# Separate buffers for convolution kernel pieces, four staging buffers for gate tiles, reordered loads and earlier weight casts in an encoder layer

## The diff under test

The eight Kall pieces get a buffer each (in VA0, the value buffer of the passes before, which is free by then) and one common semaphore. The gate copies go round four zas buffers; two of these lie where wps is loaded to, so the load of wps moves behind the last load of szr. The first two za loads are issued ahead of the four szr loads. The casts are issued at earlier scan steps, and every 4 or 5 steps where it was 5 or 6. The number of instructions, the bytes moved and the arithmetic stay the same.

```diff
--- before.py
+++ after.py
@@ -275,7 +275,7 @@
     M.SCG = [sb("SCG%d" % i, SCAN + 2304 * i, [128, 4, 9, 16], F32) for i in range(2)]
     M.CT = sb("CT", SCAN + 4608, [128, 2, 32, 16], F32)
     M.BBk = sb("BBk", SCAN + 5120, [128, 2, 32, 16], BF16)
-    M.Kall = [sb("Kall%d" % i, TMP + 1920 * i, [16, 4, 15, 16], BF16) for i in range(2)]
+    M.Kall = [sb("Kall%d" % i, VA0 + 1920 * i, [16, 4, 15, 16], BF16) for i in range(8)]
     M.Dm = sb("Dm", TMP + 4096, [16, 32, 16], F32)
     M.Ktmp = [sb("Ktmp%d" % i, TMP + 6144 + 256 * i, [16, 4, 16], F32) for i in range(2)]
 
@@ -285,7 +285,7 @@
     M.wza = sb("wza", WA_, [128, 8, 512], BF16)
     M.wps = sb("wps", TMP, [128, 4, 1024], BF16)
     M.szr = sb("szr", TMP + 8192, [128, L], BF16)
-    M.zas = [sb("zas%d" % i, TMP + 8192 + 2048 * i, [128, 512], F32) for i in range(2)]
+    M.zas = [sb("zas%d" % i, TMP + a, [128, 512], F32) for i, a in enumerate((0, 2048, 8192, 10240))]
     M.zal = [sb("zal%d" % i, a, [128, 512], F32) for i, a in enumerate(
         [PT_, PT_ + 2048] + [SCAN + 2048 * i for i in range(4)] + [QK0 + 12288, QK0 + 14336])]
     M.Ysb = sb("Ysb", QK1, [128, 8, 512], BF16)
@@ -434,32 +434,6 @@
             if hp < 3:
                 load_WA(hp + 1)
 
-        Y.wait_ge(S("pq"), 64)
-        Y.wait_ge(S("v_mm"), 16)
-        Y.dma_start(out=M.wza[:], in_=wza_d).then_inc(S("d_wza"), 16)
-        Y.wait_ge(S("tr"), 64)
-        Y.wait_ge(S("pv"), 48)
-        Y.wait_ge(S("d_ut"), 16)
-        Y.dma_start(out=M.UTr[:].rearrange("p g c -> p (g c)"), in_=ut_d).then_inc(S("d_ssm"), 16)
-        for u in range(8):
-            Y.wait_ge(S("kall"), u + 1)
-            Y.dma_start(out=kall_d[:, 8 * (u // 2) + u % 2:8 * (u // 2) + 8:2], in_=M.Kall[u % 2][:]).then_inc(S("d_kall%d" % (u % 2)), 16)
-        Y.wait_ge(S("d_kall0"), 64)
-        Y.wait_ge(S("d_kall1"), 64)
-        for t in range(8):
-            Y.dma_start(out=M.Wt[16 * t:16 * t + 16].rearrange("p g (t h) -> p g t h", t=8),
-                        in_=kall_d[:, :, 7 - t:15 - t, :]).then_inc(S("d_ssm"), 16)
-        Y.wait_ge(S("c_late"), 128)
-        for nm, t, src in (("wglu", M.wglu, wglu_d), ("wps", M.wps, wps_d)):
-            Y.dma_start(out=t[:], in_=src).then_inc(S("d_" + nm), 16)
-        for i, n in enumerate((96, 80, 80)):
-            Y.wait_ge(S("d_szb%d" % i), n)
-        for i in range(2):
-            Y.wait_ge(S("d_zas%d" % i), 128)
-        for v in range(4):
-            if v:
-                Y.wait_ge(S("hbz"), v)
-            Y.dma_start(out=M.szr[:], in_=szb_d[v]).then_inc(S("d_szr"), 16)
         def load_za(n):
             if n < 2:
                 Y.wait_ge(S("pv"), 64)
@@ -471,7 +445,32 @@
                 Y.wait_ge(S("y_mm"), 16)
             Y.dma_start(out=M.zal[ZAL[n]][:], in_=za_d[n]).then_inc(S("d_zal%d" % (n % 2) if n < 10 else "d_zall"), 16)
 
-        for n in range(16):
+        Y.wait_ge(S("pq"), 64)
+        Y.wait_ge(S("v_mm"), 16)
+        Y.dma_start(out=M.wza[:], in_=wza_d).then_inc(S("d_wza"), 16)
+        Y.wait_ge(S("tr"), 64)
+        Y.wait_ge(S("pv"), 48)
+        Y.wait_ge(S("d_ut"), 16)
+        Y.dma_start(out=M.UTr[:].rearrange("p g c -> p (g c)"), in_=ut_d).then_inc(S("d_ssm"), 16)
+        for u in range(8):
+            Y.wait_ge(S("kall"), u + 1)
+            Y.dma_start(out=kall_d[:, 8 * (u // 2) + u % 2:8 * (u // 2) + 8:2], in_=M.Kall[u][:]).then_inc(S("d_kall"), 16)
+        Y.wait_ge(S("d_kall"), 128)
+        for t in range(8):
+            Y.dma_start(out=M.Wt[16 * t:16 * t + 16].rearrange("p g (t h) -> p g t h", t=8),
+                        in_=kall_d[:, :, 7 - t:15 - t, :]).then_inc(S("d_ssm"), 16)
+        Y.wait_ge(S("c_late"), 128)
+        Y.dma_start(out=M.wglu[:], in_=wglu_d).then_inc(S("d_wglu"), 16)
+        for i in range(4):
+            Y.wait_ge(S("d_zas%d" % i), 64)
+        load_za(0)
+        load_za(1)
+        for v in range(4):
+            if v:
+                Y.wait_ge(S("hbz"), v)
+            Y.dma_start(out=M.szr[:], in_=szb_d[v]).then_inc(S("d_szr"), 16)
+        Y.dma_start(out=M.wps[:], in_=wps_d).then_inc(S("d_wps"), 16)
+        for n in range(2, 16):
             load_za(n)
         for i in range(4):
             n = (0, 2, 1, 3)[i]
@@ -644,18 +643,18 @@
                 store_WA(2, 3 + k // 8)
             if k == 13:
                 w_in_cols(wza_d, 512, 512, "c_wa3")
-            if k in (19, 24, 29, 34, 39):
-                store_WA(3, (k - 19) // 5)
-            if k == 44:
+            if k in (17, 21, 25, 29, 33):
+                store_WA(3, (k - 17) // 4)
+            if k == 37:
                 rows(wglu_d, "w_glu", "c_late")
-            if k == 50:
+            if k == 42:
                 rows(wps_d, "w_proj_ssm", "c_late")
-            if k == 56:
+            if k == 47:
                 rows(wpa_d, "w_proj_attn", "c_late")
-            if k in (62, 68, 74, 80):
-                i = (k - 62) // 6
+            if k in (52, 57, 62, 67):
+                i = (k - 52) // 5
                 w_in_cols(wg_d[i], (4096, 5120, 4608, 5632)[i], 512, "c_late")
-            if k == 86:
+            if k == 72:
                 rows(wo_d, "w_out", "c_late")
             b, i = divmod(k, 8)
             prd, tot, new = M.PRD[k % 2], M.SUM[k % 2], M.NEWR[:, i]
@@ -1243,11 +1242,11 @@
                 if hp == 3 and 2 <= t < 18:
                     n = t - 2
                     A.wait_ge(S("za_mm"), n + 1)
-                    if n >= 2:
-                        A.wait_ge(S("d_zas%d" % (n % 2)), 16 * (n // 2))
-                    A.activation(out=M.zas[n % 2][:], in_=ps[n % 3][:], func=AF.Copy).then_inc(S("za_ev"), 1)
+                    if n >= 4:
+                        A.wait_ge(S("d_zas%d" % (n % 4)), 16 * (n // 4))
+                    A.activation(out=M.zas[n % 4][:], in_=ps[n % 3][:], func=AF.Copy).then_inc(S("za_ev"), 1)
                     A.wait_ge(S("za_ev"), n + 1)
-                    A.dma_start(out=za_d[n], in_=M.zas[n % 2][:]).then_inc(S("d_zas%d" % (n % 2)), 16)
+                    A.dma_start(out=za_d[n], in_=M.zas[n % 4][:]).then_inc(S("d_zas%d" % (n % 4)), 16)
                 if hp < 3:
                     n = 16 * (hp + 1)
                     if 1 <= t < 5:
@@ -1473,14 +1472,15 @@
             pf = ps[3][r0:r0 + 16, :].rearrange("p (a i h) -> p a i h", a=4, i=8)
             pbw = ps[3][r0 + 32:r0 + 48, :].rearrange("p (a i h) -> p a i h", a=4, i=8)
             V.wait_ge(S("k_mm"), u + 1)
-            if u >= 2:
-                V.wait_ge(S("d_kall%d" % (u % 2)), 16 * (u // 2))
-            V.tensor_copy(out=M.Kall[u % 2][:, :, 0:7, :], in_=pbw[:, :, 0:7, :])
-            V.tensor_copy(out=M.Kall[u % 2][:, :, 8:15, :], in_=pf[:, :, 1:8, :])
+            if u == 0:
+                V.wait_ge(S("pv"), 48)
+                V.wait_ge(S("d_vin"), 768)
+            V.tensor_copy(out=M.Kall[u][:, :, 0:7, :], in_=pbw[:, :, 0:7, :])
+            V.tensor_copy(out=M.Kall[u][:, :, 8:15, :], in_=pf[:, :, 1:8, :])
             V.wait_ge(S("dm"), u + 1)
             tt(M.Ktmp[u % 2][:], pf[:, :, 0, :], M.Dm[:, 8 * (u // 2) + u % 2:8 * (u // 2) + 8:2, :], ALU.add).then_inc(S("dm"), 1)
             V.wait_ge(S("dm"), u + 2)
-            tt(M.Kall[u % 2][:, :, 7, :], pbw[:, :, 7, :], M.Ktmp[u % 2][:], ALU.add).then_inc(S("kall"), 1)
+            tt(M.Kall[u][:, :, 7, :], pbw[:, :, 7, :], M.Ktmp[u % 2][:], ALU.add).then_inc(S("kall"), 1)
 
         for hp in range(4):
             for t in range(NG + 2):
```

## The program it belongs to

```python
h = rms_norm(x, norm_w)
u_a, z_a, q, k, v, z_b, g = split(h @ w_in)
g_a, g_b = split(g + b_gate)
# dilated band attention of three patterns, merged by their log-sum-exp
attn = einsum('gblh,gblhd->blhd', softmax(lses), outs)
y_b = (attn * silu(z_b)) @ w_proj_attn
y_s = gelu(bidir_s5(u_a, ...))                 # states + D * u
val, gate = split(y_s @ w_glu + b_glu)
y_a = (val * sigmoid(gate) * silu(z_a)) @ w_proj_ssm
mix = sigmoid(g_a) * y_a + sigmoid(g_b) * y_b
x = x + mix @ w_out
```

## The kernel as it stood

| what | value |
|---|---|
| time, median of 3 runs | 840.82 us (832.18 to 876.02) |
| profiled execution: its time / span of the slowest core | 835.58 us / 834.5 us |
| spans of the 8 cores | 821.2 to 834.5 us |
| busy on the slowest core: PE / DVE / ACT / POOL | 718.6 / 481.3 / 412.0 / 485.1 us |
| chain that ended last: PE / DVE / ACT / DMA | 68% / 8% / 8% / 7% |
| last pass: first and last copy to zas start | 445.3 and 502.0 us |
| stores za_d<-zas, issue to landing: least / median / most | 2.0 / 2.9 / 10.1 us |
| ScalarE idle until a zas store has landed: core 2 (slowest) / core 0 / core 5 | 6.5 / 11.2 / 15.4 us |
| PE waits for DVE sgt in front of the GLU, core 2 | 6.3 us, once |
| loads of 1024 KB, issue to landing: wglu / wps / wza | 10.2 / 12.8 / 5.1 us |
| issue of szr loads: first and last | 504.8 and 533.6 us |

### Profiler output for the unedited kernel

One profiled execution on the slowest core, in us unless ns is written; L12 is line 12 of the kernel. 1 busy time (PEld: TensorE's weight loads), 2 busy tenths in 40 slices (PEclk: granted clock), 3 DMA queues, 4 the chain that ended last, 5 costly groups with the idle time before them and its releaser, 6 DMA issues.

```text
span 834.5 us, 18492 instructions; the slowest of 8 cores (821.2 to 834.5 us)
## 1 busy us (share of the span) xinstructions
PE 718.6 (86%) x5707; PEld 407.9 (49%) x5785; DVE 481.3 (58%) x873; ACT 412.0 (49%) x838; POOL 485.1 (58%) x947
## 2 busy tenths in 40 slices
PE   1556899999998999799869978699998998999986
PEld 1534567344555665555644545456443443443432
DVE  3499653774789578858975535473732432332432
ACT  4688766664677468757864455446420120220220
POOL 0199999999999999999999999600000000000000
PEclk9999999887887789999987998999999999999999
DMA  5948457315564245666768291347501402304204
GB/s 174 255 156 159 48 60 137 140 46 65 62 86 89 24 61 86 134 95 92 105 110 221 79 221 40 114 140 226 205 1 50 152 2 81 122 0 127 76 1 151
DMA packets 108663, 87.45 MB, mean 105 GB/s; under 512 B 78336, under 2 KB 93016, under 8 KB 106712
## 3 DMA queue, kind: packets, MB, share of 16 engines
q1 hardware_dynamic: 80088, 65.27, 28.7%
q0 software_dynamic: 25504, 16.52, 15.1%
q10 hardware_dynamic: 2976, 4.49, 1.6%
HBM read 83.66 MB, written 33.54 MB: 140 GB/s over the span
## 4 chain that ended last, share of the span: by engine, by line
PE 68%; DVE 8%; ACT 8%; issue 7%; DMA 7%; ACTq 1%; SPq 1%; DVEq 0%
PE ps L310 67%; ACT PT L1241 2%; DMA za_d<-zas 2%; DVE xnb L1314 2%; DMA xin<-x 1%; DVE HB L1308 1%; DMA ldt<-ssm_log_dt 1%; DMA szr<-szb_d 1%; ACT rden L1219 1%; DVE nst L1321 1%; ACT rden L1218 1%; DVE qbf L1308 1%; DMA out<-xres 1%; ACT sq L1074 1%; DMA vtok<-VA 0%
## 5 line engine op out<-in xcount | busy, mean ns | idle before, releaser
L310 PE MATMUL ps<-WA,xnT 128*128 128x512 bf16 (+1 forms) x987 | 158.6, 315 | 23.5 <-DVE qbf L1308 14.5
L310 PEld LDWEIGHTS ps<-WA,xnT 128*128 128x128 bf16 x1024 | 81.4, 103 | 91.9 <-issue 59.0
L310 PE MATMUL ps<-xnT,wg 128*128 128x512 bf16 x502 | 115.0, 379 | 0.6
L1301 ACT ACTIVATE sga<-ps,bias 128x512 f32<-128x512 f32 x32 | 22.0, 687 | 140.5 <-PE ps L310 140.4
L1241 ACT ACTIVATE PT<-ps 128x1024 bf16<-128x1024 f32 (+2 forms) x64 | 61.2, 957 | 37.8 <-PE ps L310 37.1
L310 PEld LDWEIGHTS ps<-xnT,wg 128*128 128x128 bf16 x512 | 50.0, 98 | 60.7 <-issue 0.5
L1308 DVE TENSOR_TENSOR PT<-PT,s_band 128x1024 bf16<-128x1024 bf16 (+2 forms) x64 | 52.3, 817 | 46.7 <-ACT PT L1241 46.4
L508 POOL TENSOR_TENSOR SX<-SUE,PRE 128x64 bf16<-128x64 f32 x127 | 72.1, 568 | 0.3 <-POOL NEWR L508 0.2
L310 PE MATMUL ps<-wo,mixT 128*128 128x512 bf16 x252 | 61.9, 408 | 11.1 <-DVE mixT L1308 10.9
L310 PE MATMUL ps<-QKT 64*128 64x128 bf16 (+3 forms) x624 | 50.3, 289 | 20.3 <-ACT PT L1241 16.7
L508 POOL TENSOR_TENSOR PRD<-M,NEWR 128x128 f32<-128x128 f32 x127 | 62.8, 495 | 0.1
(11 more groups left out here) (186 smaller groups left out, 1488.2 us busy)
## 6 DMA issues: line engine op xcount, KB each, us to landing
xin<-x SPq DMA_DIRECT2D x16, 512.0 KB, 5.7
xres<-x SPq DMA_DIRECT2D x16, 512.0 KB, 4.1
out<-xres SPq DMA_DIRECT2D x16, 512.0 KB, 4.8
VA<-vtok SPq DMA_DIRECT2D x64, 64.0 KB, 4.2
wg_d<-w_in POOLq DMA_DIRECT2D x4, 1024.0 KB, 9.6
za_d<-zas ACTq DMA_DIRECT2D x16, 256.0 KB, 2.9
zal<-za_d SPq DMA_DIRECT2D x16, 256.0 KB, 3.2
wg<-wg_d SPq DMA_DIRECT2D x4, 1024.0 KB, 13.6
```

Of the source, the lines that this page charges most:

```text
L310: return T.matmul(out, lhsT, rhs, start=start, stop=stop, skip_group_check=True)
L1301: A.activation(out=M.sga[n % 2][:], in_=pt[:], func=AF.Sigmoid, bias=M.bgate[:, k:k + 1]).then_inc(S(kind), 1)
```

## Measured

Slower: a run takes 0.7% more time than it did.

The kernel became slower by a little: 839.97 us (836.6 to 912.51, 22 runs) against 836.07 us (827.54 to 878.68, 22 runs), a ratio of 1.007 with the 95% interval 1.0051 to 1.009. Some runs of every set are disturbed, the cores of one die taking longer at a lower clock; they make the upper ends (one of the four times without the last scan steps on the changed kernel, four of the six with filler matmuls), and every ratio leaves them out.

The account below looks back on a forecast made before the run. TensorE was taken to set the time almost everywhere; 4 us from gate stores plus 0.2 us from za loads minus 1 us for wps gave about 3 us off 835.6 us: 833 us, 8 times in 10 between 824 and 842.

Parts of the forecast that it names:

- The scan: GpSimd's scan before the second half of the state outputs: ends some 20 us ahead of its last reader; gain 0.
- the casts: Casts issued at earlier scan steps: none of their readers was seen waiting; gain 0.
- The clock: TensorE behind the last-pass stall: clock 0.65 for 12 us, of which a shorter stall may keep some.
- The gate stores: End of the last attention pass: four buffers remove ScalarE's waits of 1.62 and 4.57 us; gain 2 to 5, say 4 us.
- The za loads: In front of the GLU: four szr loads in turn through one buffer stay the limit, so early za loads gain 0.2 us.
- The cost put on wps: GLU loads: wps queued before the third za tile makes it some 3 us later; 0 to 2 us reach TensorE, put at 1.
- The way to slower that was named: Za tiles late through the GLU, TensorE stalling 3 us per half at low clock, denser casts delaying value loads: 845 us.
- Kall, misread: Eight Kall buffers: VectorE never waited for a Kall store; gain 0.

## Looking back

### Why the prediction was wrong

The forecast was a gain of 3 us, to 833 us. The kernel takes 839.97 us, inside the range that was given but on the other side: slower by 0.7% (ratio 1.007, 1.0051 to 1.009).

**The main cause.** The new buffers, those for the gate tiles above all, do more than was expected: the last attention pass gets about 10 us shorter, and the work behind it starts 14.9 us sooner. But the second half of the state outputs needs the end of GpSimd's scan, and TensorE now stands 11.8 to 18.9 us in front of it on every core, where before one core waited 1.9 us. So the start of the second half is at 543.1 us on the mean of the cores, as before (542.7 us). Behind the wait the granted clock is 0.50 for 30 us on all eight cores, where before it was 0.51 to 0.52 on three; the stretch from there to the end takes 292.5 us instead of 285.0 us. These 7.5 us are what the mean core loses. The kernel's time is that of the slowest core, which before was mostly one with more of the low clock than the rest (over the whole span 0.951 on the slowest cores of 29 executions, 0.963 on the others). Over these 29 and 19 executions after, the mean span rose from 824.8 to 834.1 us and the slowest only from 834.3 to 838.8 us. With the last 16 of 128 scan steps left out of both kernels, so that nothing waits for the scan, the changed kernel takes 816.55 us (ratio to the whole kernel before 0.976) and the kernel before 824.3 us (0.987): the win of the pass is real and is lost at the scan.

**The scan, the step that failed.** The prediction said that the scan ends some 20 us ahead of its last reader, and gave it no part in the sum. That slack was read on core 2, whose last scan step starts at 532.1 us and whose second half starts at 550.2 us. On core 5 the two were 533.2 and 535.5 us, with a wait of 1.89 us for GpSimd in the timeline: no slack at all. The last copy of states ended 7.2 us ahead of the second half on the mean of the cores (535.5 and 542.7 us) and 15.5 us ahead on core 2. The work was pulled ahead by 14.9 us, so TensorE would have waited 7.7 us even with the scan as it was; with the scan ending 7.3 us later, at 542.8 us, that makes 15.0 us, and 15.5 us were measured. Even with core 2's slack, a slack is a cap on every gain in front of it, and it has to be written beside the gain.

**The scan was also slower.** Its last step began at 541.3 instead of 533.2 us, its first at 200.5 instead of 200.0 us, so it took 7.6 us longer. The denser casts show in that with 1.3 us or nothing: with the casts put back to their old steps the scan took 339.5 us, with the change 340.8 us, and in an execution with the change's casts and filler matmuls 339.6 us. In the changed kernel the GLU of the first half runs beside the last scan steps, and both engines slow down where two operands of VectorE lie in SBUF. VectorE and GpSimd, changed kernel, core 5:

```profile
525.43 0.91 DVE L1307 TENSOR_TENSOR szt<-szt,zal 128x512 f32<-128x512 f32 x1
526.26 0.74 DVE L1554 SCALAR_TENSOR_TENSOR sgt<-ps,bias,sgt 128x512 f32<-128x512 f32 x1
```

```profile
524.54 0.42 POOL L507 TENSOR_TENSOR PRD<-M,NEWR 128x128 f32<-128x128 f32 x1
524.92 0.87 POOL L507 TENSOR_TENSOR PRE<-M,NEWR 128x128 f32<-128x128 f32 x1
525.76 0.82 POOL L507 TENSOR_TENSOR SUM<-PRD,SX 128x64 f32<-128x64 f32 x1
526.54 0.39 POOL L507 TENSOR_TENSOR SUE<-PRE,SX 128x64 f32<-128x64 f32 x1
```

The product szt takes 0.91 us here and 0.69 us in the kernel before on core 2, where the scan had ended; the sums beside it take 0.82 us (SUM), and 0.39 us (SUE) a moment later. The product that reads ps from PSUM takes 0.74 and 0.75 us. The Trainium skill (GPSIMD Engine Reference, Specifications) says the same: GpSimd's way into SBUF is shared with VectorE, and they contend when a VectorE instruction has two SBUF inputs; the trace agrees. From step 112 to step 127 the scan took 37.9 us before and 42.2 us after, on the mean of the cores, so 4.3 of the 7.6 us lie where the GLU now runs beside it on every core. The other 3.3 us were there at step 112 and aren't traced to one thing.

**The clock.** The prediction counted on a better clock behind a shorter stall in the last pass, and had a low clock only behind late za tiles; it had no price for a new wait at the scan. The size is shown by cores of one execution: with 60 matmuls put in front of the wait as filler, a core that idled for 0.67 us kept the clock at 1.00 and needed 280.0 us to its end, and a core that idled for 6.51 us had 0.50 and needed 294.0 us. The Trainium skill (TensorE: Matmul & The Clock Gate, What's actually happening) has the same two levels and the fall behind idle time; the trace agrees.

**The gate stores, right in kind and too small.** Forecast: 2 to 5 us, from core 2, where ScalarE waited 6.5 us for stores. On core 2 the 16 copies did get 4.4 us shorter (56.7 to 52.3 us). The other cores waited 6.3 to 16.9 us, and on the mean the copies took 62.1 us and take 52.3 us now. The prediction named the waits of cores 0 and 5 and set them aside because these cores were not the slowest; but which core is the slowest changes from run to run, and the pass was slow on most. That the number of gate buffers does it, and not wps out of the way, is shown by two runs with eight Kall buffers, the casts at their old steps and wps late: 61.1 us with two gate buffers, 52.6 us with four. The prediction also had the stores land sooner without wps, and gave the casts no effect. The stores do land sooner (a median of 2.2 to 2.7 us by core, 2.1 to 5.5 before), but it is the casts that do it: with them at their old steps and wps still late it was 5.7 to 6.8 us. Whether the earlier casts alone would have shortened the pass with two buffers was not run. The remaining 4 us of the 14.9 were there when the pass began; in the execution before, cores 2 and 3 began it at 445 us and the other six at 425 to 434 us, so that is the scatter of single executions and no effect of the change that could be shown.

**The za loads and wps.** That the early za loads bring nearly nothing because the four szr loads in turn open the GLU, held: the product with szr ends just ahead of the gate product in both kernels, and TensorE waits 3.6 us in front of the GLU on the mean of the cores, where it was 3.8 us. The cost put on wps, 1 us behind a tile some 3 us later, hardly came: the third za tile is waited for during 0.17 to 1.12 us (mean 0.49), where it was 0.21 to 0.48 us (mean 0.38). The wait for the last szr, just ahead of wps in the queue, is 4.0 us on the mean and was 3.9 us, so wps doesn't show there either. All of this lies in front of the wait for the scan, where it costs nothing. The way to slower that was named, late za tiles behind wps, played no part; with the za loads put back and the casts put back the kernel still took 837.77 us (ratio 1.0026, 1.0000 to 1.0052) with the same wait for the scan and the same low clock.

**Kall, misread.** The prediction said that VectorE never waited for a store of Kall, and put the eight buffers at nothing. That holds on cores 2 and 3 only. On the other six VectorE waited 5.8 to 8.4 us in all for these stores, and TensorE then 3.4 to 7.3 us for VectorE. Kernel before, core 0, VectorE and TensorE:

```profile
452.78 0.62 DVE L1478 CAST Kall<-ps 16x448 bf16<-16x448 f32 x1 [4.62 <-DMA kall_d<-Kall]
```

```profile
442.77 0.23 PE L310 MATMUL ps<-CAre,BBk 64*16 64x128 bf16 x2 [2.77 <-DVE Kall L1308]
```

On these six cores the 16 gate copies took 63.0 to 64.7 us, on cores 2 and 3 56.7 and 56.9 us. After the change VectorE waits for no Kall store on any core. With eight Kall buffers but two gate buffers, and the casts at their old steps, VectorE didn't wait for Kall either and the copies still took 61.1 us, so the Kall buffers alone don't bring the 10 us; whether four gate buffers would without them was not run.

### What to carry to other kernels

Before adding up what a faster stage gives, list what each later stage waits for and how much earlier than its use that comes, on every core and not only on the slowest; the smallest slack caps the sum. An engine that is busy from end to end off the critical path, as GpSimd was here, is the first candidate. And a gain that ends in a wait of TensorE can turn into a loss, as the 30 us behind the wait then ran at the lower clock here.

### What the runs showed of the hardware

The low clock stayed while TensorE was busy. In the second half of the state outputs most matmuls are small (weights of 64 by 64, 128 columns). In the first 30 us from its start TensorE was busy for 28.67 us at a granted clock of 0.50 in the changed kernel on core 5 (347 matmuls recorded), and for 28.62 us at 1.00 with the filler on core 2 (471). In the changed kernel the clock of core 5 rose between 575 and 576 us, among the matmuls of the gelu tiles, whose weights are 128x128. The Trainium skill (TensorE: Matmul & The Clock Gate, What's actually happening) has the full clock back behind sustained work; by the profile's busy share this stretch was sustained work, and the clock stayed low, so for such matmuls the measurement decides.

The clock need not be low when the stretch begins. In the kernel before, cores 0, 1 and 5 began it at 1.00, at 539.8, 541.5 and 535.5 us, and had 0.50 within 2 us, with TensorE busy from there on (on core 0 for 24.00 of the 24 us from 541 to 565, all at 0.50). Just ahead they had waited 1.60, 1.60 and 1.89 us, and 3.20, 4.00 and 3.58 us in front of the GLU some 10 us earlier. The length of the wait hardly mattered for the price either: these three cores had tails of 289.9 to 290.0 us, and after the change core 0, with a wait of 18.9 us, had 290.2 us.
